# Two blocks' probability transposes side by side in an attention loop on one core

## Chip, core and metric

The kernel runs on one NeuronCore of a Trainium2 (trn2) chip. The metric is the device time of one execution in microseconds (us), and lower is better. Five engines work side by side: TensorE (PE), VectorE (DVE), ScalarE (ACT), GpSimd (POOL) and SyncE (SP), which issues the DMAs.

## What is computed

A two-layer decoder trunk for one sequence of 512 tokens, model width 1024, all in float32. Layer 0 mixes tokens by causal attention with forget gates, layer 1 by a short gated convolution. The part that matters here is the attention, for 16 heads of width 64:

```python
def one_block(args):                      # a block is 128 queries, against all keys
    qi, ci, start = args
    logits = jnp.einsum('bqhd,bkhd->bhqk', qi, k).astype(jnp.float32) * scale
    logits = logits + ci[..., :, None] - c_keys[:, :, None, :]
    ...
    logits = jnp.where(causal[None, None], logits, -jnp.inf)
    probs = jax.nn.softmax(logits, axis=-1)
    return jnp.einsum('bhqk,bkhd->bqhd', probs.astype(v.dtype), v)
```

Its result is gated by silu(z), projected, normalised and added to the residual; a gated per-layer embedding follows. Layer 1 has the same shape with the convolution in place of attention.

## The kernel before

Activations lie with features on partitions and the 512 tokens in the free dimension. A float32 product is made from three fast products of rounded parts (`w_hi` by `act_hi`, `w_hi` by `act_lo`, `w_lo` by `act_hi`, lines 1056 to 1058). Weights stream in as 128 x 1024 slots: SP loads `w_raw`, ACT rounds it to `w_hi` (`weight_hi`, L474), POOL subtracts to get `w_lo` (`weight_lo`, L416).

Attention goes by pairs of heads. The function `turn` on each engine works on two pairs at once: it *projects* q, k, v and z of pair m (four steps of 8 k-tiles), and it *attends* for pair m - 1. Turn 0 only projects, turns 1 to 7 do both (turn 1 stands alone, 2 to 7 are a hardware loop of two turns an iteration), turn 8 attends while PE begins the output projection. So eight turns attend. Each turn has 16 groups, g = 0 to 15. A group holds six projection matmuls of 512 columns (in turn 8 three), and around them PE does what the tables at lines 77 to 82 name. The order of every engine's instructions is written out by these tables; there is no scheduler.

A unit u = 0 to 7 is one head (u // 4) and one block of 128 queries (i = u % 4, which sees i + 1 blocks of keys). For a unit:

- `SCORE_AT`: PE makes the scores into `ps_sc[u % 2]` (L1140, L1142); DVE adds the bias and takes the negated maximum (`score_logits`, L779 to L781), into `logit[u % 4]`; ACT takes the exponential and its sum (`score_exp`, L534). DVE divides by the sum one group later (`normalise`, L788 and L790), and this raises `prob_ready`.
- `TRANSPOSE_AT`: PE transposes the i + 1 tiles of probabilities (L1065), after `prob_ready` and after the PSUM bank is free (`tr_free`). ACT rounds the bank into `pt_hi` (`pt_round`, L544), DVE subtracts to get `pt_lo` (`pt_rest`, L796), and that frees the bank. There are three banks, `ps_tr[(u + 1) % 3]`, so unit u takes the bank that unit u - 3 left. The transposes of v at g = 14 take bank 0.
- `PV_AT`: after the four units of a head, PE multiplies with v (L1172, L1173), once the last `pt_lo` is there. ACT and DVE add the halves (`head_half` L553, `head_sum` L802), from `SUM_AT`.

In the same groups DVE scales the projections out of PSUM (`scale`, L813), ACT and DVE split q and k (L574, L842, L580, L850). Within one group, each engine does its items in the order of its code: DVE scales, then `score_logits`, then `normalise` of the group before, then `pt_rest`, then q and k; ACT does `pt_round`, then `score_exp`, then the rest. The score of unit u must also wait until unit u - 4 has been transposed, since they share a `logit` buffer.

## Time and profile before

| | |
|---|---|
| time, median of 3 runs | 638.24 us (637.01 to 639.7) |
| the profiled execution's own time | 638.95 us |
| its span, first to last instruction | 637.2 us |
| busy: PE, PE weight loads, DVE, ACT, POOL | 98%, 81%, 61%, 51%, 47% |
| granted TensorE clock, mean | 1.00 of full speed |

The span is the stretch between the first and last instruction; the rest of the execution's time lies around it. The busy shares are averages over stages with different limits, so what a change in one stage is worth has to be read from that stage: attention's turns that attend fill the span from about 37 to 266 us. Matmuls are pipelined, so a matmul's duration overlaps the next one's; the cost of one is the distance from its start to the next start.

### The profile page before, as it was taken

What the parts mean: (1) busy time and instruction counts of PE and PEld (TensorE: products, weight loads), DVE (VectorE), ACT (ScalarE), POOL (GpSimd) and SP (SyncE); (2) the same over time, 40 slices, a digit from 0 to 9 for tenths busy, and PEclk for the clock granted to TensorE, in tenths of its full rate; (3) what the DMA queues carried; (4) which work ended last, traced back from release to release, by engine and by line L of the source; (5) the groups of instructions that cost most, each with busy time, mean ns of one, the idle gap of its engine ahead of it and who ended that gap; (6) DMA issues with size and microseconds to landing.
All of it is one profiled execution on the core that took longest, in us unless ns stands there. A gap on an engine that the chain in (4) does not pass through costs nothing.

```text
span 637.2 us, 9284 instructions
## 1 busy us (share of the span) xinstructions
PE 627.2 (98%) x2928; PEld 516.5 (81%) x2928; DVE 387.6 (61%) x779; ACT 326.1 (51%) x563; POOL 300.6 (47%) x404
## 2 busy tenths in 40 slices
PE   7999999999999999999999999999999999999997
PEld 4887888888888888888787888888888888887886
DVE  5648786787878697645968735342434343367864
ACT  7738566665656576565666633231222222466451
POOL 1876554636455465200357557546544742002470
PEclk9999999999999999999999999999999999999999
DMA  6363333333433333045103323323223331351031
GB/s 206 109 181 137 108 108 112 120 129 112 113 111 121 128 127 108 34 158 173 33 3 105 125 67 111 119 99 106 91 81 117 99 132 67 116 182 66 1 132 67
DMA packets 27161, 68.69 MB, mean 108 GB/s; under 512 B 3568, under 2 KB 10096, under 8 KB 27136
## 3 DMA queue, kind: packets, MB, share of 16 engines
q1 hardware_dynamic: 27136, 68.37, 33.3%
q8 instruction: 14, 0.23, 0.1%
q14 instruction: 11, 0.09, 0.0%
HBM read 66.23 MB, written 2.13 MB: 107 GB/s over the span
## 4 chain that ended last, share of the span: by engine, by line
PE 88%; DVE 3%; POOL 3%; issue 2%; ACT 2%; DMA 1%; SPq 0%; DVEq 0%; POOLq 0%
PE ps_pj L1056 25%; PE ps_pj L1058 24%; PE ps_pj L1057 24%; PE ps_tr L1065 3%; POOL w_lo L416 3%; PE ps_o L1173 2%; PE ps_o L1172 1%; PE ps_tr L1056 1%; PE ps_tr L1058 1%; PE ps_tr L1057 1%; PE ps_sc L1142 1%; PE ps_sc L1140 1%; DMA w_raw<-in_weights 1%; DVE pt_lo L796 1%; PE ps_o L1097 1%
## 5 line engine op out<-in xcount | busy, mean ns | idle before, releaser
L416 POOL TENSOR_TENSOR w_lo<-w_raw,w_hi 128x256 fp32r<-128x256 f32 x316 | 242.3, 800 | 131.6 <-ACT w_hi L474 131.4
L1056 PE MATMUL ps_pj<-act_hi,w_hi 128*128 128x512 f32 (+1 forms) x728 | 287.6, 395 | 0.8 <-issue 0.5
L1058 PE MATMUL ps_pj<-act_hi,w_lo 128*128 128x512 f32 (+1 forms) x728 | 282.5, 388 | 0.0
L1057 PE MATMUL ps_pj<-act_lo,w_hi 128*128 128x512 f32 (+1 forms) x728 | 282.2, 388 | 0.0
L1058 PEld LDWEIGHTS ps_pj<-act_hi,w_lo 128*128 128x128 f32 x728 | 136.7, 188 | 28.4
L1056 PEld LDWEIGHTS ps_pj<-act_hi,w_hi 128*128 128x128 f32 x728 | 136.9, 188 | 27.5 <-issue 2.7
L1057 PEld LDWEIGHTS ps_pj<-act_lo,w_hi 128*128 128x128 f32 x728 | 137.0, 188 | 24.6
L474 ACT CAST w_hi<-w_raw 128x1024 fp32r<-128x1024 f32 x96 | 100.5, 1048 | 91.1 <-DMA w_raw<-in_weights 68.6
L451 POOL TENSOR_TENSOR acc<-acc,sq 128x512 f32<-128x512 f32 x14 | 22.4, 1602 | 115.9 <-ACT sq L630 115.6
L424 POOL TENSOR_TENSOR bias<-bias,future 128x128 f32<-128x128 f32 x64 | 34.3, 567 | 69.8 <-DMA bias<-negc_scratch 69.8
L534 ACT ACTIVATE logit<-logit,nmax 128x128 f32<-128x128 f32 (+1 forms) x64 | 36.0, 563 | 44.6 <-DVE nmax L781 44.4
L913 DVE TENSOR_TENSOR w_lo<-w_raw,w_hi 128x1024 fp32r<-128x1024 f32 x17 | 20.8, 1225 | 25.1 <-ACT w_hi L474 25.1
L796 DVE TENSOR_TENSOR pt_lo<-ps_tr,pt_hi 128x128 fp32r<-128x128 f32 (+1 forms) x64 | 30.6, 481 | 8.1 <-ACT pt_hi L544 7.9
L790 DVE TENSOR_SCALAR logit<-logit,rrec 128x128 f32<-128x128 f32 (+1 forms) x64 | 33.3, 521 | 2.3
L781 DVE CUSTOM_DVE_ANT_0 logit<-ps_sc,bias 128x128 f32<-128x128 f32 (+1 forms) x64 | 31.1, 488 | 2.8 <-PE ps_tr L1065 1.3
L544 ACT CAST pt_hi<-ps_tr 128x128 fp32r<-128x128 f32 (+1 forms) x64 | 26.9, 424 | 6.6 <-PE ps_tr L1065 5.7
L1065 PE MATMUL ps_tr<-ident,logit 128*128 128x128 f32 x160 | 28.2, 274 | 1.1 <-DVE logit L790 1.1
L1033 DVE TENSOR_TENSOR cv_z<-ps_pj,rs 128x512 f32<-128x512 f32 x8 | 5.5, 691 | 38.1 <-PE ps_pj L1058 38.1
L1065 PEld LDWEIGHTS ps_tr<-ident,logit 128*128 128x128 f32 x160 | 20.6, 140 | 8.6 <-DVE logit L790 2.4
L1013 DVE TENSOR_TENSOR cv_w<-ps_pj,cv_c 128x512 f32<-128x512 f32 x8 | 5.5, 692 | 31.1 <-PE ps_pj L1058 31.1
L802 DVE TENSOR_TENSOR o_u<-ps_o,o_half 64x512 f32<-64x512 f32 x16 | 11.0, 688 | 21.9 <-ACT o_half L553 21.7
L842 DVE TENSOR_TENSOR q_lo<-scaled,q_hi 64x512 fp32r<-64x512 f32 x32 | 23.0, 718 | 1.9 <-ACT q_hi L574 1.5
(149 smaller groups left out, 748.3 us busy)
## 6 DMA issues: line engine op xcount, KB each, us to landing
w_raw<-in_weights SPq DMA_DIRECT2D x100, 512.0 KB, 3.4
bias<-negc_scratch SPq DMA_DIRECT2D x16, 256.0 KB, 7.4
bias<-negc_scratch SPq DMA_DIRECT2D x16, 192.0 KB, 6.2
xT<-in_xT SPq DMA_DIRECT2D x8, 256.0 KB, 4.0
bias<-negc_scratch SPq DMA_DIRECT2D x16, 128.0 KB, 4.9
out<-xT SPq DMA_DIRECT2D x7, 256.0 KB, 2.0
bias<-negc_scratch SPq DMA_DIRECT2D x16, 64.0 KB, 3.3
p_in<-in_pT SPq DMA_DIRECT2D x2, 512.0 KB, 4.6
```

Source lines behind the costliest of these rows:

```text
L416: last = nc.gpsimd.tensor_tensor(w_lo[place % RING][:, tiles], w_raw[stream(place) % RAW][:, tiles], w_hi[place % RING][:, tiles], ALU.sub ...
L424: nc.gpsimd.tensor_tensor(diagonal, diagonal, future[:], ALU.add).then_inc(bias_ready[h], 1)
L474: nc.scalar.copy(w_hi[place % RING][:], w_raw[position % RAW][:]).then_inc(w_hi_done, 1)
L534: nc.scalar.activation(logit[b][:, 0:n], logit[b][:, 0:n], ACT.Exp, scale=-1.0, bias=nmax[:, b:b + 1], accum_out=rsum[:, b:b + 1]).then_in ...
L544: nc.scalar.copy(causal(pt_hi, i), ps_tr[n % TR_BANKS][:, 0:(i + 1) * P].rearrange("p (k c) -> p k c", c=P)).then_inc(pt_hi_done, 1)
L781: nc.vector.tensor_tensor_reduce(out=logit[b][:, 0:n], in0=ps_sc[u % 2][:, 0:n], in1=bias[h][:, i, 0:n], scale=-1.0, scalar=3e38, op0=ALU. ...
L790: nc.vector.tensor_scalar(logit[b][:, 0:n], logit[b][:, 0:n], rrec[:, b:b + 1], None, ALU.mult).then_inc(prob_ready, 1)
L796: nc.vector.tensor_tensor(causal(pt_lo, i), ps_tr[n % TR_BANKS][:, 0:(i + 1) * P].rearrange("p (k c) -> p k c", c=P), causal(pt_hi, i), AL ...
L1056: nc.tensor.matmul(out, w_h, a[0][:, k, tokens], start=k == first, stop=False)
L1057: nc.tensor.matmul(out, w_h, a[1][:, k, tokens], start=False, stop=False)
L1058: end = nc.tensor.matmul(out, w_l, a[0][:, k, tokens], start=False, stop=k == last)
L1065: last = nc.tensor.transpose(ps_tr[n % TR_BANKS][:, t * P:(t + 1) * P], tile, ident[:])
```

## The change

One table and the three places that read it. Before, each unit is transposed in a group of its own: 3, 4, 5, 6 for the first head and 9, 10, 11, 12 for the second. Now units 0 and 1 are both transposed in group 4, units 2 and 3 in group 6, units 4 and 5 in group 10, units 6 and 7 in group 12. `pt_round` on ACT and `pt_rest` on DVE follow the same table. Nothing else changes.

```diff
--- before.py
+++ after.py
@@ -75,7 +75,7 @@
 ACT_G = [2 * KT, 5 * KT]
 
 SCORE_AT = {0: 0, 1: 1, 2: 2, 3: 3, 6: 4, 7: 5, 8: 6, 9: 7}
-TRANSPOSE_AT = {3: 0, 4: 1, 5: 2, 6: 3, 9: 4, 10: 5, 11: 6, 12: 7}
+TRANSPOSE_AT = {4: [0, 1], 6: [2, 3], 10: [4, 5], 12: [6, 7]}
 PV_AT = {8: 0, 13: 1}
 SUM_AT = {9: 0, 14: 1}
 WEIGHTS_AT = 2
@@ -557,8 +557,9 @@
                 b = m0 % 2
                 s = STEP_QKVZ + 4 * m0
                 for g in range(GROUPS):
-                    if attend and g in TRANSPOSE_AT:
-                        pt_round(TRANSPOSE_AT[g], m0, jj)
+                    if attend:
+                        for u in TRANSPOSE_AT.get(g, []):
+                            pt_round(u, m0, jj)
                     if attend and g in SCORE_AT:
                         score_exp(SCORE_AT[g], m0, jj)
                     if g == 1 and attend:
@@ -828,8 +829,9 @@
                         score_logits(SCORE_AT[g], m0, jj)
                     if attend and g - 1 in SCORE_AT:
                         normalise(SCORE_AT[g - 1], m0, jj)
-                    if attend and g in TRANSPOSE_AT:
-                        pt_rest(TRANSPOSE_AT[g], m0, jj)
+                    if attend:
+                        for u in TRANSPOSE_AT.get(g, []):
+                            pt_rest(u, m0, jj)
                     if g == 2 and attend:
 
                         dve.wait_ge(z_tanh_done, m)
@@ -1114,8 +1116,7 @@
                 for g in range(GROUPS):
                     j = g // 4
                     s = STEP_QKVZ + 4 * m0 + j
-                    if attend and g in TRANSPOSE_AT:
-                        u = TRANSPOSE_AT[g]
+                    for u in TRANSPOSE_AT.get(g, []) if attend else []:
                         pe.wait_ge(prob_ready, count(u + 1 - 8, 8, m0, jj))
                         wait(pe, tr_free[(USE_T + u) % TR_BANKS], tr_uses(USE_T + u, m0, jj))
                         transposes(USE_T + u, [logit[u % LOGIT_BUFS][:, k * P:(k + 1) * P] for k in range(u % TT + 1)])
```

On PE, in the second head of the first attention turn, groups 11 and 12 (`ps_tr0` to `ps_tr2` are the three banks; a line number of the change is two higher here). Before:

```order
L1065 MATMUL ps_tr1<-ident,logit2 128x128 [waits tr_free1,prob_ready]
L1065 MATMUL ps_tr1<-ident,logit2 128x128 x2
L1056 MATMUL ps_pj0<-act0_hi,w_hi2 128x512
L1057 MATMUL ps_pj0<-act0_lo,w_hi2 128x512
L1058 MATMUL ps_pj0<-act0_hi,w_lo2 128x512
L1056 MATMUL ps_pj0<-act0_hi,w_hi2 128x512
L1057 MATMUL ps_pj0<-act0_lo,w_hi2 128x512
L1058 MATMUL ps_pj0<-act0_hi,w_lo2 128x512
L1065 MATMUL ps_tr2<-ident,logit3 128x128 [waits tr_free2,prob_ready]
L1065 MATMUL ps_tr2<-ident,logit3 128x128 x3
L1056 MATMUL ps_pj1<-act0_hi,w_hi3 128x512 [waits pj_free1,w_ready]
```

and with the change:

```order
L1058 MATMUL ps_pj0<-act0_hi,w_hi2 128x512
L1059 MATMUL ps_pj0<-act0_lo,w_hi2 128x512
L1060 MATMUL ps_pj0<-act0_hi,w_lo2 128x512
L1058 MATMUL ps_pj0<-act0_hi,w_hi2 128x512
L1059 MATMUL ps_pj0<-act0_lo,w_hi2 128x512
L1060 MATMUL ps_pj0<-act0_hi,w_lo2 128x512
L1067 MATMUL ps_tr1<-ident,logit2 128x128 [waits tr_free1,prob_ready]
L1067 MATMUL ps_tr1<-ident,logit2 128x128 x2
L1067 MATMUL ps_tr2<-ident,logit3 128x128 [waits tr_free2,prob_ready]
L1067 MATMUL ps_tr2<-ident,logit3 128x128 x3
L1058 MATMUL ps_pj1<-act0_hi,w_hi3 128x512 [waits pj_free1,w_ready]
```

The three transposes of unit 6 have gone behind the six projection matmuls of group 11 and stand right ahead of the four of unit 7; the waits of each unit are kept.

On DVE, in the first turn of the loop, groups 3 to 5, first head. Before:

```order
L788 RECIPROCAL rrec<-rsum 128x1 [waits exp_done]
L790 TENSOR_SCALAR logit2<-logit2,rrec 128x384 [waits rec_done]
L796 TENSOR_TENSOR pt_lo<-ps_tr1,pt_hi 128x128 [waits pt_hi_done]
L812 REGISTER_ALU
L813 SCALAR_TENSOR_TENSOR scaled0<-ps_pj0,rs 128x512 [waits pj_done]
L788 RECIPROCAL rrec<-rsum 128x1 [waits exp_done]
L790 TENSOR_SCALAR logit3<-logit3,rrec 128x512 [waits rec_done]
L796 TENSOR_TENSOR pt_lo<-ps_tr2,pt_hi 128x2x128 [waits pt_hi_done]
```

and with the change:

```order
L789 RECIPROCAL rrec<-rsum 128x1 [waits exp_done]
L791 TENSOR_SCALAR logit2<-logit2,rrec 128x384 [waits rec_done]
L813 REGISTER_ALU
L814 SCALAR_TENSOR_TENSOR scaled0<-ps_pj0,rs 128x512 [waits pj_done]
L789 RECIPROCAL rrec<-rsum 128x1 [waits exp_done]
L791 TENSOR_SCALAR logit3<-logit3,rrec 128x512 [waits rec_done]
L797 TENSOR_TENSOR pt_lo<-ps_tr1,pt_hi 128x128 [waits pt_hi_done]
L797 TENSOR_TENSOR pt_lo<-ps_tr2,pt_hi 128x2x128 [waits pt_hi_done]
```

The `pt_lo` subtract of unit 0 (128x128) has moved from ahead of the scaling of q and the division of unit 3 (`logit3`) to behind both.

On ACT, in the last attention turn, groups 8 to 11, second head. Before:

```order
L534 ACTIVATE logit2,rsum<-logit2,nmax 128x384 [waits logit_ready]
L544 CAST pt_hi<-ps_tr2 128x128 [waits pv_done,tr_done]
L534 ACTIVATE logit3,rsum<-logit3,nmax 128x512 [waits logit_ready]
L553 COPY o_half<-ps_o 64x512 [waits o_free,pv_done]
L544 CAST pt_hi<-ps_tr0 128x2x128 [waits tr_done]
L544 CAST pt_hi<-ps_tr1 128x3x128 [waits tr_done]
```

and with the change:

```order
L534 ACTIVATE logit2,rsum<-logit2,nmax 128x384 [waits logit_ready]
L534 ACTIVATE logit3,rsum<-logit3,nmax 128x512 [waits logit_ready]
L553 COPY o_half<-ps_o 64x512 [waits o_free,pv_done]
L544 CAST pt_hi<-ps_tr2 128x128 [waits pv_done,tr_done]
L544 CAST pt_hi<-ps_tr0 128x2x128 [waits tr_done]
L544 CAST pt_hi<-ps_tr1 128x3x128 [waits tr_done]
```

The cast of unit 4 (128x128) has moved behind the exponential of unit 7 (`logit3`) and the copy of the first head's half.

## Rows read from the trace of the kernel before

**Rows 1.** The page, busy us of TensorE over the span (share, instructions)

```profile
PE 627.2 (98%) x2928; PEld 516.5 (81%) x2928; DVE 387.6 (61%) x779; ACT 326.1 (51%) x563; POOL 300.6 (47%) x404
```

**Rows 2.** The page, the chain that ended last, by engine

```profile
PE 88%; DVE 3%; POOL 3%; issue 2%; ACT 2%; DMA 1%; SPq 0%; DVEq 0%; POOLq 0%
```

**Rows 3.** Windows: one loop turn (m = 4), under its heads of columns

```profile
core 0: us, PE busy (x) PEld busy (x) DVE busy (x) ACT busy (x) POOL busy (x), PEclk, DMA share, GB/s
...
127.00:156.70 29.70, 29.70 (x154) 24.99 (x154) 22.95 (x65) 18.65 (x41) 16.32 (x25) 1.00 0.38 115
```

**Rows 4.** Timeline of PE in that turn: start us, us, engine, line, operation, count

```profile
134.62 0.27 PE L1065 MATMUL ps_tr<-ident,logit 128*128 128x128 f32 x1
134.65 0.47 PE L1140 MATMUL ps_sc<-k_st,q_hi 128*128 128x512 f32 x1
134.96 0.39 PE L1142 MATMUL ps_sc<-k_st,q_lo 128*128 128x512 f32 x1
...
139.90 0.60 PE L1065 MATMUL ps_tr<-ident,logit 128*128 128x128 f32 x4
...
151.79 0.60 PE L1065 MATMUL ps_tr<-ident,logit 128*128 128x128 f32 x4
152.14 0.48 PE L1056 MATMUL ps_pj<-act_hi,w_hi 128*128 128x512 f32 x1
152.46 0.39 PE L1057 MATMUL ps_pj<-act_lo,w_hi 128*128 128x512 f32 x1
152.69 0.40 PE L1058 MATMUL ps_pj<-act_hi,w_lo 128*128 128x512 f32 x1
...
154.97 0.39 PE L1172 MATMUL ps_o<-pt_hi,v_st 128*128 128x512 f32 x1
```

**Rows 5.** Timelines of VectorE (DVE) and ScalarE (ACT) in that turn

```profile
136.95 0.28 DVE L796 TENSOR_TENSOR pt_lo<-ps_tr,pt_hi 128x128 fp32r<-128x128 f32 x1
137.15 0.68 DVE L813 SCALAR_TENSOR_TENSOR scaled<-ps_pj,rs 128x512 f32<-128x512 f32 x1
...
137.93 0.69 DVE L790 TENSOR_SCALAR logit<-logit,rrec 128x512 f32<-128x512 f32 x1
...
153.47 0.67 DVE L796 TENSOR_TENSOR pt_lo<-ps_tr,pt_hi 128x512 fp32r<-128x512 f32 x1
...
149.34 0.58 ACT L553 COPY o_half<-ps_o 64x512 f32<-64x512 f32 x1
```

**Rows 6.** Timelines of PE, DVE and ACT in the first attention turn

```profile
48.86 0.40 PE L1058 MATMUL ps_pj<-act_hi,w_lo 128*128 128x512 f32 x1
50.08 0.66 PE L1065 MATMUL ps_tr<-ident,logit 128*128 128x128 f32 x4 [0.82 <-DVE logit L790]
...
65.06 0.39 PE L1058 MATMUL ps_pj<-act_hi,w_lo 128*128 128x512 f32 x1
65.63 0.50 PE L1172 MATMUL ps_o<-pt_hi,v_st 128*128 128x512 f32 x1 [0.18 <-DVE pt_lo L796]
...
49.42 0.60 DVE L790 TENSOR_SCALAR logit<-logit,rrec 128x512 f32<-128x512 f32 x1
...
64.90 0.67 DVE L796 TENSOR_TENSOR pt_lo<-ps_tr,pt_hi 128x512 fp32r<-128x512 f32 x1
...
47.19 1.05 ACT L474 CAST w_hi<-w_raw 128x1024 fp32r<-128x1024 f32 x1 [3.26 <-DMA w_raw<-in_weights]
```

**Rows 7.** Timelines of PE, DVE and ACT in the last attention turn

```profile
254.03 0.55 PE L1065 MATMUL ps_tr<-ident,logit 128*128 128x128 f32 x3 [0.24 <-DVE logit L790]
...
265.19 0.50 PE L1172 MATMUL ps_o<-pt_hi,v_st 128*128 128x512 f32 x1 [0.28 <-DVE pt_lo L796]
...
264.00 1.14 DVE L796 TENSOR_TENSOR pt_lo<-ps_tr,pt_hi 128x384 fp32r<-128x384 f32 x2
...
260.00 0.27 ACT L544 CAST pt_hi<-ps_tr 128x128 fp32r<-128x128 f32 x1 [0.58 <-PE ps_tr L1065]
...
262.05 0.58 ACT L553 COPY o_half<-ps_o 64x512 f32<-64x512 f32 x1
```

## The prediction

> **What bounds the kernel now.** I read the shares first, then the chain of waits, the stages, and last the single instructions around the transposes. TensorE (PE) is busy for 627.2 of 637.2 us [rows 1], and the chain that ended last is 88% PE [rows 2]. One turn of the attention loop takes 29.7 us and has PE busy for all of it at a granted clock of 1.00, while VectorE (DVE) works 22.95 us and ScalarE (ACT) 18.65 us [rows 3]. So in the six loop turns (m = 2 to 7) only two things can change the time: the work that PE does in a turn, and a new wait of PE. The two turns around the loop differ. In the first attention turn (m = 1) PE idles before two of its steps [rows 6], in the last one (m = 8, where a group has three projection matmuls in place of six) again [rows 7]. That is all that the change touches: some 230 us of the span, and about 1.8 us of PE waits in it.
>
> **What the change does to PE's own work.** In each of the 8 turns that attend, units 0, 2, 4 and 6 are transposed one group later (3 to 4, 5 to 6, 9 to 10, 11 to 12) and then stand right ahead of units 1, 3, 5 and 7. No instruction is added or removed: 160 transposes before and after. Eight separate bursts of 1, 2, 3, 4, 1, 2, 3, 4 become bursts of 3, 7, 3 and 7.
>
> What does a burst cost? Take the start of the burst to the start of the second matmul behind it, and subtract one plain step of 0.23 us (152.46 to 152.69). One transpose: 134.62 to 134.96 is 0.34, less 0.23 leaves 0.11 us. Four transposes: 151.79 to 152.46 is 0.67, less 0.23 leaves 0.44 us [rows 4]. That is 0.11 us for each transpose, with nothing left over for the burst as such. By this 3 + 7 costs 1.10 us against 0.11 + 0.22 + 0.33 + 0.44 = 1.10 us: **nothing is gained or lost**. The matmul behind a burst does take longer to its next start (152.14 to 152.46 is 0.32 us, 0.09 over a plain step), which looks like a price per burst; but the burst's own first transpose is cheap by as much (134.62 to 134.65 is 0.03 us), and the two cancel. A run of seven is not in the trace, so its price is bounded: if the 0.09 us were saved at each of the 4 x 8 = 32 merges, 2.9 us would go; if instead PE stalled for 0.05 us at the semaphore wait that now stands between two short transposes, 1.6 us would come. I take zero for both: the linear cost speaks against the first, and at 134.65 a scores matmul that has waits of its own starts 0.03 us behind a single transpose, with no stall [rows 4], which speaks against the second.
>
> **New waits in a loop turn.** Unit u goes to PSUM bank (u + 1) mod 3, and needs its probabilities (`prob_ready`) and a free bank (`tr_free`, released by the `pt_lo` subtract of unit u - 3). In the turn at 127 us:
> - PE reaches group 4 about 0.11 us earlier (unit 0 is gone from group 3) and leaves it at the old time. Unit 1 has long been ready; unit 0 more so.
> - DVE: `pt_lo` of unit 0 stood at 136.95, ahead of the scaling of q (137.15) and the normalising of unit 3 (137.93, 0.69 us) [rows 5]. Now it stands behind both. Normalising of unit 2 was over by then, at 137.0; scaling fills 0.6 to 137.6, normalising 3 takes to about 138.4, then `pt_lo` 0 takes 0.28 to **138.7**. Unit 3 needs that bank. PE gets to unit 3 at 139.90 [rows 4], as before, since the same work lies ahead of it. Slack 1.2 us, where it was 2.7.
> - Group 10 is the same picture: unit 7 takes unit 4's bank. `pt_hi` 4 on ACT is now behind the exponential of unit 7 and the copy of head 0, which ran from 149.34 for 0.58 us [rows 5]. Cast and subtract of unit 4, 0.27 and 0.28 us, follow: `pt_lo` 4 ends at about 150.5. Unit 7 started at 151.79 [rows 4] and keeps that time. Slack 1.3 us.
> - The second head's product with V starts at 154.97 [rows 4], and its last `pt_lo` began at 153.47 and took 0.67 us, to 154.14 [rows 5]: slack 0.8 us. Now `pt_lo` 6 comes behind the scaling of v, `pt_lo` 7 follows it, and the end stays within 0.1 us of 154.1, as the last unit is transposed when it was. The first head's product with V has more room.
> - The scores of unit 4 reuse the buffer of unit 0, whose transpose still ends 3 us earlier. The weight casts on ACT in groups 2, 6, 10 and 14 keep their places to within 0.5 us, so the DMA queue and GpSimd's (POOL's) subtracts behind them have no new wait; POOL's stream has no instruction moved.
>
> So a loop turn stays at 29.7 us: **0.0 us in six turns.**
>
> **The first attention turn.** ACT is held by a late weight load until 47.19 + 1.05 = 48.24. PE finished group 5 at 48.86 + 0.23 = 49.09 and started unit 3 at 50.08, 0.99 us lost, released by the normalising of unit 3 (49.42, 0.60 us, to 50.02) [rows 6]. DVE did `pt_lo` 0 ahead of that; now ACT goes to the exponential of unit 3 first and DVE scales q while it waits, so normalising 3 ends near 49.63, an estimate from these durations. But `pt_lo` 0 is then late next: 49.63 + 0.28 is 49.9, and unit 3 needs its bank. So it starts near 49.95: 0.13 us gained, not 0.45. Behind it, V's product of the second head would have started at 65.06 + 0.23 = 65.29 and did at 65.63, behind a `pt_lo` of 64.90 + 0.67 [rows 6]. I find the chain there some 0.5 us earlier, so the wait goes and the turn ends 0.13 + 0.34 = **0.47 us earlier**. Ends: 0.1 us later, or 0.99 + 0.34 = 1.3 us earlier if both waits vanished.
>
> **The last turn.** PE is idle 0.24 us ahead of unit 2 and 0.28 us ahead of the last V product [rows 7]. The first only moves: PE reaches unit 3 early, and waits for `pt_lo` 0 behind normalising 3 to about 255.1, when unit 3 started before as well. In the second head `pt_hi` 4 was cast at 260.00, after 0.58 us in which ACT idled; now it comes behind the copy of head 0 (262.05 + 0.58), and its `pt_lo`, 0.28 us, is done in the chain that ended at 264.00 + 1.14 [rows 7]. Less the 0.11 us by which the scores of unit 7 come earlier, that is **0.17 us later**. Ends: 0.5 earlier (both waits gone), 0.6 later (two such subtracts in the chain).
>
> **Sum.** 0.0 - 0.47 + 0.17 = -0.3 us. The profiled execution took 638.95 us, of which 637.2 is the span: it would be 638.65. The median of the three runs is 638.24, 0.7 below the profiled one, so the forecast is **637.9 us**. Less than 0.5% (3.2 us) can't be told from no change in a measurement of this kernel, whose own three runs lie 2.7 us apart.
>
> **Rivals.**
> - **Merged bursts are cheaper (gain).** 32 merges at 0.09 us: 637.9 - 2.9 = 635.0, just over 0.5%. For it: the 0.32 us step behind each burst. Against it: 1 and 4 transposes cost 0.11 and 0.44 us. Chance 0.04.
> - **Slower: unit 3 waits for its bank in every turn.** `pt_lo` 0 is now behind two more DVE instructions, and `pt_lo` 4 behind two more on ACT. It decides once `pt_lo` 0 ends after 139.90, 1.2 us later than I place it. Price: what unit 3 lost in the first turn, 0.99 us, times 6 = 5.9 us, 643.8 us. For it: the first turn shows DVE and ACT a full microsecond late when a weight load is late. Against it: in the loop ACT had the exponential of unit 3 out by the time DVE wanted it, and slack remains. Chance 0.04.
> - **A stall inside the burst**, 0.05 us x 32: 639.5 us. Chance 0.06.
> - **The clock falls behind a run of seven.** If those transposes counted as idleness and the clock went from 2.4 to 1.2 GHz from a burst to the end of its group, each of the 16 bursts of seven would take 0.77 + 6 x 0.23 = 2.15 us more, 34 us in all: 672 us. Bursts of four left the granted clock at 1.00 in the whole turn [rows 3]. Chance 0.01. The Trainium skill, TensorE: Matmul & The Clock Gate, Part 4: PE-mode transpose, says that a transpose does not count as PE work for the clock gate, which is the rule that speaks against this change; by it the time would be this rival's 672 us. No run of the kernel before shows a clock below full in the loop, though 24 of each turn's PE instructions are such transposes.
>
> **How the numbers follow.** No change in the loop and small shifts around it: 0.85. With the burst stall (0.06) that is 0.91 within 0.5%; faster 0.04; slower 0.05 with the two slow rivals. The range takes in the spread of the runs (about 1.5 us either way for a median of three against another), the ends of the two edge turns and the burst stall: 636.1 to 639.8.
>
> **What would show it.** Right: the bursts of seven span about 0.77 us; a loop turn is 29.7 us with PE busy throughout; `pt_lo` 0 ends some 1 us ahead of unit 3; unit 3 of the first turn waits for a `pt_lo`, not for a normalising. Wrong: idle time of PE ahead of unit 3 or 7 in the loop turns, a loop turn over 29.8 or under 29.6 us, a granted clock below 1.00, or a burst of seven that costs other than 0.77 us.

## The result, and the profile after

| | before | with the change |
|---|---|---|
| median of the runs taken with the result | 638.12 us (16 runs, 636.69 to 640.51) | 639.69 us (16 runs, 638.02 to 641.77) |
| ratio, with its 95% interval | | 1.0024 [1.0013, 1.0036] |
| the profiled execution's own time, its span | 638.95, 637.2 us | 639.36, 637.6 us |

The changed kernel is slower by 1.6 us, a quarter of a per cent. That lies within the 0.5% that the prediction called no change and within its range, but the interval excludes 1, and the prediction had the sign the other way: 0.3 us faster.

The busy times of the page after, and four groups of its fifth part (line, engine, operation, count, then busy us and mean ns of one, then the idle time ahead of them):

```profile
PE 627.4 (98%) x2928; PEld 517.7 (81%) x2928; DVE 397.2 (62%) x779; ACT 325.1 (51%) x563; POOL 304.8 (48%) x404
...
L416 POOL TENSOR_TENSOR w_lo<-w_raw,w_hi 128x256 fp32r<-128x256 f32 x316 | 248.9, 820 | 118.7 <-ACT w_hi L474 118.6
...
L844 DVE TENSOR_TENSOR q_lo<-scaled,q_hi 64x512 fp32r<-64x512 f32 x32 | 30.7, 961 | 2.2 <-ACT q_hi L575 1.5
...
L1067 PE MATMUL ps_tr<-ident,logit 128*128 128x128 f32 x160 | 23.2, 273 | 1.7 <-DVE pt_lo L797 1.7
```

and three of the same groups on the page of before, where the line numbers are up to two lower:

```profile
L416 POOL TENSOR_TENSOR w_lo<-w_raw,w_hi 128x256 fp32r<-128x256 f32 x316 | 242.3, 800 | 131.6 <-ACT w_hi L474 131.4
...
L842 DVE TENSOR_TENSOR q_lo<-scaled,q_hi 64x512 fp32r<-64x512 f32 x32 | 23.0, 718 | 1.9 <-ACT q_hi L574 1.5
L1065 PE MATMUL ps_tr<-ident,logit 128*128 128x128 f32 x160 | 28.2, 274 | 1.1 <-DVE logit L790 1.1
```

Instruction counts are the same and PE is 0.2 us busier [rows 1]. What stands out is VectorE: 9.6 us more work for the same 779 instructions, 7.7 us of it in the 32 `q_lo` subtracts, which nobody moved in the code. A single transpose lasts what it did (273 ns against 274), and the idle time of PE ahead of the transposes has gone from 1.1 us, behind normalising, to 1.7 us, behind `pt_lo`.

**The loop turns.** The same stretch as in [rows 3], under the same columns:

```profile
127.00:156.70 29.70, 29.70 (x154) 25.12 (x153) 24.45 (x65) 18.50 (x40) 16.05 (x25) 1.00 0.33 113
```

PE is busy throughout and the granted clock is 1.00, as before. DVE works 24.45 us where it worked 22.95. The timeline of PE in that turn, a burst of three and the two of seven [rows 4]:

```profile
136.21 0.49 PE L1067 MATMUL ps_tr<-ident,logit 128*128 128x128 f32 x3
136.46 0.48 PE L1058 MATMUL ps_pj<-act_hi,w_hi 128*128 128x512 f32 x1
136.77 0.39 PE L1059 MATMUL ps_pj<-act_lo,w_hi 128*128 128x512 f32 x1
...
139.30 0.93 PE L1067 MATMUL ps_tr<-ident,logit 128*128 128x128 f32 x7
...
151.22 0.93 PE L1067 MATMUL ps_tr<-ident,logit 128*128 128x128 f32 x7
```

By the rule of the prediction the burst of three costs 136.77 - 136.21 - 0.23 = 0.33 us, 0.11 for each transpose. The second matmul behind the burst that began at 151.22 starts at 152.21, so seven cost 0.99 - 0.23 = 0.76 us, against 0.77 worked out. From one V transpose of g = 14 to that of the next turn it is 29.75 or 29.76 us in each of the six loop turns, against 29.72 in five of six before. So a loop turn costs 0.03 us more, some 0.2 us over six.

DVE, ACT and POOL around the first burst of seven [rows 5]:

```profile
137.43 1.02 DVE L791 TENSOR_SCALAR logit<-logit,rrec 128x512 f32<-128x512 f32 x1
137.43 3.92 POOL L416 TENSOR_TENSOR w_lo<-w_raw,w_hi 128x256 fp32r<-128x256 f32 x4
138.38 0.61 DVE L797 TENSOR_TENSOR pt_lo<-ps_tr,pt_hi 128x128 fp32r<-128x128 f32 x2
138.91 1.84 DVE L844 TENSOR_TENSOR q_lo<-scaled,q_hi 64x512 fp32r<-64x512 f32 x2
```

`pt_lo` of unit 0 is the first of the two at 138.38, ends near 138.7 as placed, and PE comes for the bank past 139.6 (139.30 and three transposes of 0.11 us): a new wait has not formed. In the timeline of before:

```profile
136.77 3.15 POOL L416 TENSOR_TENSOR w_lo<-w_raw,w_hi 128x256 fp32r<-128x256 f32 x4
...
139.65 0.56 DVE L796 TENSOR_TENSOR pt_lo<-ps_tr,pt_hi 128x384 fp32r<-128x384 f32 x1 [0.70 <-ACT pt_hi L544]
...
140.12 1.37 DVE L842 TENSOR_TENSOR q_lo<-scaled,q_hi 64x512 fp32r<-64x512 f32 x2
```

There the `pt_lo` of unit 2 stood ahead of `q_lo` and waited 0.70 us for its cast. Now that it has moved to group 6 with unit 3, `q_lo` starts 1.2 us earlier, at 138.91, while POOL is in the middle of its four `w_lo` subtracts. Its two parts take 1.84 us where they took 1.37, and the four of `w_lo` 3.92 where they took 3.15.

**The first attention turn** [rows 6]:

```profile
46.89 1.05 ACT L474 CAST w_hi<-w_raw 128x1024 fp32r<-128x1024 f32 x1 [2.96 <-DMA w_raw<-in_weights]
...
48.68 0.16 DVE L789 RECIPROCAL rrec<-rsum 128x1 f32<-128x1 f32 x1 [1.78 <-ACT logit L534]
48.88 0.84 DVE L791 TENSOR_SCALAR logit<-logit,rrec 128x512 f32<-128x512 f32 x1
49.65 0.61 DVE L797 TENSOR_TENSOR pt_lo<-ps_tr,pt_hi 128x128 fp32r<-128x128 f32 x2
50.07 0.63 PE L1067 MATMUL ps_tr<-ident,logit 128*128 128x128 f32 x4 [0.86 <-DVE pt_lo L797]
...
53.50 1.84 DVE L844 TENSOR_TENSOR q_lo<-scaled,q_hi 64x512 fp32r<-64x512 f32 x2
54.02 3.31 POOL L416 TENSOR_TENSOR w_lo<-w_raw,w_hi 128x256 fp32r<-128x256 f32 x4 [2.49 <-ACT w_hi L474]
55.40 0.06 DVE L780 MEMSET gap<- 128x1 f32 x1
...
65.38 0.50 PE L1173 MATMUL ps_o<-pt_hi,v_st 128*128 128x512 f32 x1
```

Unit 3 waits for `pt_lo` 0 and no longer for its normalising, as said. But it starts at 50.07 where it started at 50.08, though the late weight's cast came 0.30 us earlier here (46.89 against 47.19). Its normalising begins earlier behind that cast (48.88 - 46.89 = 1.99 us against 2.23), but takes 0.84 us in place of 0.60 [rows 6] and so ends no earlier, 2.83 us behind the cast in both. Further on, the same place in the turn of before:

```profile
53.93 1.39 DVE L842 TENSOR_TENSOR q_lo<-scaled,q_hi 64x512 fp32r<-64x512 f32 x2
...
54.85 3.17 POOL L416 TENSOR_TENSOR w_lo<-w_raw,w_hi 128x256 fp32r<-128x256 f32 x4 [3.55 <-ACT w_hi L474]
55.38 0.06 DVE L779 MEMSET gap<- 128x1 f32 x1
```

Here the second head's `q_lo` starts 0.43 us earlier with the change (53.50 against 53.93), takes 0.45 us longer (1.84 against 1.39), and what follows it on DVE, the bias of unit 5's scores, starts at 55.40 against 55.38. The lead is spent. POOL's subtracts begin earlier too, 54.02 - 46.89 = 7.13 us behind the cast against 54.85 - 47.19 = 7.66, because ScalarE's cast of that weight comes 0.53 us earlier. With the change they begin ahead of the second part of `q_lo`, and before, behind it.

**The last turn** [rows 7]:

```profile
254.87 0.61 DVE L797 TENSOR_TENSOR pt_lo<-ps_tr,pt_hi 128x128 fp32r<-128x128 f32 x2
255.30 0.63 PE L1067 MATMUL ps_tr<-ident,logit 128*128 128x128 f32 x4 [0.60 <-DVE pt_lo L797]
...
262.77 1.04 ACT L544 CAST pt_hi<-ps_tr 128x128 fp32r<-128x128 f32 x3
263.07 0.70 DVE L797 TENSOR_TENSOR pt_lo<-ps_tr,pt_hi 128x128 fp32r<-128x128 f32 x2 [0.21 <-ACT pt_hi L544]
263.50 0.63 PE L1067 MATMUL ps_tr<-ident,logit 128*128 128x128 f32 x4 [0.21 <-DVE pt_lo L797]
264.28 1.20 DVE L797 TENSOR_TENSOR pt_lo<-ps_tr,pt_hi 128x384 fp32r<-128x384 f32 x2
265.53 0.50 PE L1173 MATMUL ps_o<-pt_hi,v_st 128*128 128x512 f32 x1
```

PE is idle 0.60 + 0.21 = 0.81 us ahead of units 3 and 7, where it was idle 0.24 + 0.28 = 0.52. The last V product starts at 265.53 against 265.19, in a turn that began 0.13 us earlier (245.23 against 245.36), so up to there this turn lost 0.47 us.

### The profile page after: what moved, and what is told of

It is laid out like the page before. It is cut to its first block, busy times and chain, and to the rows that moved or that the text cites. A ratio compares the mean times of both kernels' runs of the same rounds, so it can differ in the third digit from the quotient of the medians.

```text
span 637.6 us, 9287 instructions
## 1 busy us (share of the span) xinstructions
PE 627.4 (98%) x2928; PEld 517.7 (81%) x2928; DVE 397.2 (62%) x779; ACT 325.1 (51%) x563; POOL 304.8 (48%) x404
## 4 chain that ended last, share of the span: by engine, by line
PE 59%; POOL 21%; issue 17%; ACT 1%; DVE 1%; DMA 1%; POOLq 0%; SPq 0%; DVEq 0%; ACTq 0%
PE ps_pj L1058 17%; PE ps_pj L1060 17%; PE ps_pj L1059 17%; POOL w_lo L416 17%; POOL bias L424 4%; PE ps_tr L1058 1%; PE ps_tr L1060 1%; PE ps_tr L1059 1%; PE ps_o L1099 1%; DMA f_raw<-in_f_weights 1%; ACT act_hi L491 0%; PE ps_sc L1060 0%; PE ps_sc L1059 0%; PE ps_sc L1058 0%; PE ps_o L1073 0%
## 5 line engine op out<-in xcount | busy, mean ns | idle before, releaser
L416 POOL TENSOR_TENSOR w_lo<-w_raw,w_hi 128x256 fp32r<-128x256 f32 x316 | 248.9, 820 | 118.7 <-ACT w_hi L474 118.6
L424 POOL TENSOR_TENSOR bias<-bias,future 128x128 f32<-128x128 f32 x64 | 32.0, 531 | 79.2 <-DMA bias<-negc_scratch 79.2
L791 DVE TENSOR_SCALAR logit<-logit,rrec 128x128 f32<-128x128 f32 (+1 forms) x64 | 31.7, 495 | 2.3
L844 DVE TENSOR_TENSOR q_lo<-scaled,q_hi 64x512 fp32r<-64x512 f32 x32 | 30.7, 961 | 2.2 <-ACT q_hi L575 1.5
L797 DVE TENSOR_TENSOR pt_lo<-ps_tr,pt_hi 128x128 fp32r<-128x128 f32 (+1 forms) x64 | 28.8, 482 | 1.7 <-ACT pt_hi L544 1.7
L544 ACT CAST pt_hi<-ps_tr 128x128 fp32r<-128x128 f32 (+1 forms) x64 | 24.8, 426 | 5.4 <-PE ps_tr L1067 5.1
L1067 PE MATMUL ps_tr<-ident,logit 128*128 128x128 f32 x160 | 23.2, 273 | 1.7 <-DVE pt_lo L797 1.7
```

The costliest lines, as they stand in the source:

```text
L416: last = nc.gpsimd.tensor_tensor(w_lo[place % RING][:, tiles], w_raw[stream(place) % RAW][:, tiles], w_hi[place % RING][:, tiles], ALU.sub ...
L424: nc.gpsimd.tensor_tensor(diagonal, diagonal, future[:], ALU.add).then_inc(bias_ready[h], 1)
L791: nc.vector.tensor_scalar(logit[b][:, 0:n], logit[b][:, 0:n], rrec[:, b:b + 1], None, ALU.mult).then_inc(prob_ready, 1)
L797: nc.vector.tensor_tensor(causal(pt_lo, i), ps_tr[n % TR_BANKS][:, 0:(i + 1) * P].rearrange("p (k c) -> p k c", c=P), causal(pt_hi, i), AL ...
L844: last = nc.vector.tensor_tensor(q_lo[b][h][r * DH:r * DH + DH, :], scaled[0][part, :], q_hi[b][h][part, :], ALU.subtract)
L1067: last = nc.tensor.transpose(ps_tr[n % TR_BANKS][:, t * P:(t + 1) * P], tile, ident[:])
```

## The experiments

After the result three theories stood. One: the small terms, wrongly sized, above all waits for a late `pt_lo` in the first and last turn. The second: a granted clock that falls in some executions because of the bursts. The third: a difference between the executions that no single profile shows. Seven kernels take the table by turn: `TRANSPOSE_AT` becomes a dict of tables, and the three places read `TRANSPOSE_AT[m0].get(g, [])`, where `m0` is 1 for the first attention turn, 2 and 3 for the loop turns, 8 for the last. With

```diff
+TOGETHER = {4: [0, 1], 6: [2, 3], 10: [4, 5], 12: [6, 7]}
+APART = {3: [0], 4: [1], 5: [2], 6: [3], 9: [4], 10: [5], 11: [6], 12: [7]}
```

the diffs below show one line each. All ratios are to runs of the kernel before on the same chip. The columns from the traces are the length of the first turn, the sum of the six loop turns and the last turn (from the last V transpose of g = 14 to the first matmul behind attention). They are sums over records, worked out from each kernel's timeline of PE. Each numbered kernel ran 12 times. The ratio compares all the runs and is not the quotient of the two medians: that would be 1.0007 for e4 and 1.0015 for e8.

| kernel | median us (runs) | before | ratio [95%] | first turn | loop, 6 turns | last turn |
|---|---|---|---|---|---|---|
| kernel before (profile shown ahead) | | | | 31.30 | 178.40 | 21.15 |
| the change (profile above) | 639.69 (16) | 638.12 | 1.0024 [1.0013, 1.0036] | 31.03 | 178.52 | 21.63 |
| e1, the change again | 639.47 (12) | 638.23 | 1.0014 [1.0000, 1.0029] | 30.56 | 178.52 | 21.38 |
| e2, together in the loop only | 638.77 | 638.23 | 1.0006 [0.9992, 1.0020] | 30.65 | 178.52 | 21.57 |
| e3, together in the edge turns only | 638.79 | 638.23 | 1.0003 [0.9991, 1.0016] | 30.74 | 178.35 | 21.63 |
| e4, before again | 638.68 (12) | 638.23 | 1.0000 [0.9986, 1.0013] | 30.50 | 178.35 | 20.98 |
| e5, apart in the last turn | 638.55 | 637.98 | 1.0006 [0.9989, 1.0024] | 31.06 | 178.53 | 21.04 |
| e6, units 4 and 5 apart | 639.11 | 637.98 | 1.0020 [1.0004, 1.0036] | 31.04 | 178.48 | 21.35 |
| e7, waits moved in the first turn | 639.65 | 637.98 | 1.0022 [1.0004, 1.0039] | 29.08 | 179.70 | 21.43 |
| e8, together in the last turn only | 639.17 | 638.20 | 1.0003 [0.9984, 1.0022] | 29.77 | 178.32 | 21.45 |
| e9, last turn, first head only | 638.38 (12) | 638.20 | 1.0004 [0.9988, 1.0019] | 29.77 | 178.32 | 21.20 |
| e10, last turn, second head only | 638.12 | 638.20 | 1.0001 [0.9983, 1.0018] | 30.99 | 178.32 | 21.10 |

### e1: the change once more

No edit.

> The changed kernel once more, for the granted clock of every execution. Theory A (edge turns): the loss is in the last attention turn, where units 3 and 7 wait for their PSUM bank; the profile shows PE idle some 0.6 and 0.2 us ahead of them, the clock is 1.00 as before, and the time is 0.2 to 0.4 us above the kernel before. Theory B (clock): part of the executions shows a mean clock below 0.998, and those are the slow ones, 640.5 us and more, while the kernel before shows none such. Theory C (runs of the kernel before and after differ in something that no single profile shows): again +1.0 to +2.0 us in the median, clocks alike.

Measured: 639.47 us, ratio 1.0014 [1.0000, 1.0029], with the loop turns exactly as in the first profile. The loss repeats, though this interval only just reaches 1; the two ratios are 0.14% and 0.24%. The median is 1.2 us above, with clocks alike, which is what the third theory asked for and more than the first allowed (0.2 to 0.4 us). Of the 12 executions 3 had a mean granted clock below 0.9985; of the 35 runs of the kernel before, 11 had. The clock varies from one execution to the next, but no more with the change than without it.

### e4: the kernel before once more

No edit; it says what a difference of nothing looks like.

> The kernel before as a candidate of its own, for the noise of the comparison and the clocks of its executions: 0.0 us within 0.7 us. Theory B wants no execution below 0.998 here.

Measured: 1.0000 [0.9986, 1.0013], though its median is 0.45 us above that of the 35 runs beside it. Its first turn took 30.50 us where the profile shown ahead has 31.30. So a single trace's first turn cannot be compared with another's as it stands. And 4 of its 12 executions had the lower clock.

### e2: together in the loop turns only

```diff
+TRANSPOSE_AT = {0: {}, 1: APART, 2: TOGETHER, 3: TOGETHER, 8: APART}
```

> Units are transposed together in the six loop turns alone; the first and the last attention turn keep the order of before. Theory A: +0.2 us against the kernel before (0.035 us in each loop turn, from the transpose of unit 4 that no longer stands behind V's product), and no wait of PE for pt_lo in the last turn ahead of unit 3. Theory B: the same clock losses as the whole change, +1.5 us. Theory C, if it lies in the loop: +1.0 to +1.5 us.

Measured: 1.0006 [0.9992, 1.0020]. The loop turns sum to 178.52 us, to the hundredth what they take with the change, and 0.17 more than in e4: this part of the loss is the loop's own. The last turn, which is written as before, took 21.57 us, no less than with the change. Its timelines of DVE and PE have a reason:

```profile
246.17 1.30 DVE L863 SCALAR_TENSOR_TENSOR o_u<-o_u,z_silu 128x512 f32<-128x512 f32 x1
...
253.69 0.55 PE L1069 MATMUL ps_tr<-ident,logit 128*128 128x128 f32 x3 [0.24 <-DVE logit L793]
```

POOL was at its `w_lo` subtracts from 241.31 to 246.92. In e8 they were over at 245.07 and this multiplication, at 245.34, took 0.69 us. Everything on DVE behind it is late by as much, and PE idles ahead of unit 2. The last turn thus has a spread of its own in the traces, which this run shows to be as large as the effect looked for. The loop's +0.2 us and a last turn without a wait ahead of unit 3 came as the first theory had them.

### e3: together in the first and last turn only

```diff
+TRANSPOSE_AT = {0: {}, 1: TOGETHER, 2: APART, 3: APART, 8: TOGETHER}
```

> The opposite: together in the first and the last attention turn alone, apart in the six loop turns. Theory A: +0.1 to +0.3 us against before (about -0.25 in the first turn, +0.45 in the last). Theory B: no clock loss, so +0.2 us. If the edge turns hold the 1.5 us of the median: +1.2 us or more.

Measured: 1.0003 [0.9991, 1.0016]; loop 178.35 us as in e4, last turn 21.63 us as with the change. So the lengthened loop turn goes with the loop's tables. The last turn is long here, where it is together, and in e2, where it is apart, so these two runs do not say what its own table costs. By time alone neither half can be told from nothing.

### e5: apart in the last turn

```diff
+TRANSPOSE_AT = {0: {}, 1: TOGETHER, 2: TOGETHER, 3: TOGETHER, 8: APART}
```

> Together everywhere but in the last attention turn. Theory A (the last turn waits for banks): PE waits there for unit 2's normalising and for the last pt_lo as before, not for pt_lo of units 0 and 4; the last turn, from the v transposes of turn 7 to the first product into ps_tr, is 21.0 to 21.2 us where the change had 21.4 to 21.6, and the time falls from +1.3 to about +0.8 us against before. Rival (the loss is spread over the run by something else): the last turn gets no shorter than 21.4 us.

Measured: 1.0006 [0.9989, 1.0024], last turn 21.04 us, which is back at the 20.98 and 21.15 of e4 and before. Two other kernels with this turn apart are far above that, e2 (21.57) and e7 (21.43). With this one turn undone the ratio falls from 1.0024 or 1.0014 to 1.0006; the intervals overlap, so that is a hint and no more. Its trace also holds a stretch at half clock, at the very start, which is told of below.

### e8, e9, e10: together in the last turn only, both heads or one

```diff
 e8
+TRANSPOSE_AT = {0: {}, 1: APART, 2: APART, 3: APART, 8: TOGETHER}
 e9: 8 is
+LAST = {4: [0, 1], 6: [2, 3], 9: [4], 10: [5], 11: [6], 12: [7]}
 e10: 8 is
+LAST = {3: [0], 4: [1], 5: [2], 6: [3], 10: [4, 5], 12: [6, 7]}
```

> Together in the last attention turn alone, apart in turns 1 to 7. Theory A (the last turn holds most of the loss): the last turn is 21.4 to 21.6 us where e4 had 20.98 and the profile of before 21.15, turns 2 to 7 take 178.35 us as before, and the time is 0.5 to 0.9 us above before. Rival D (the last turn suffers from the phase that POOL and the DMAs reach in the loop turns, not from its own order): 21.0 to 21.2 us here, and no loss.

> In the last turn only the first head's units are together (0, 1 and 2, 3). If the wait for pt_lo 0 ahead of unit 3 is what costs: the last turn is 0.2 us or more longer than in e4 and the time rises by 0.2 to 0.5 us. If the second head makes up for it, because its V product waits for the DVE chain in any case: 21.0 to 21.1 us.

> In the last turn only the second head's units are together (4, 5 and 6, 7). My working of the prediction says +0.17 us: the cast and subtract of unit 4 come into the chain behind the exponential of unit 7. If that chain is longer than I took it (the change's profile has unit 7 wait for pt_lo 4 until 263.50, and the last V product wait behind it): +0.3 to +0.4 us, the last turn at 21.3 to 21.4 us.

Measured: last turn 21.45 us in e8, 21.20 in e9, 21.10 in e10, against 20.98 in e4, so 0.5 for both heads, 0.2 for the first and 0.1 for the second by itself. The first head costs what was expected of it, and the second about what the prediction's own working gave it (+0.17). The times are 1.0003, 1.0004 and 1.0001, none of which can be told from 1, so the 0.5 to 0.9 us expected of e8 was not seen in time. The idle times of PE say where it goes. In e8:

```profile
253.67 0.63 PE L1069 MATMUL ps_tr<-ident,logit 128*128 128x128 f32 x4 [0.45 <-DVE pt_lo L799]
```

In e9, where the second head is as before:

```profile
252.58 0.61 DVE L799 TENSOR_TENSOR pt_lo<-ps_tr,pt_hi 128x128 fp32r<-128x128 f32 x2
253.00 0.63 PE L1069 MATMUL ps_tr<-ident,logit 128*128 128x128 f32 x4 [0.37 <-DVE pt_lo L799]
...
263.09 0.50 PE L1175 MATMUL ps_o<-pt_hi,v_st 128*128 128x512 f32 x1 [0.29 <-DVE pt_lo L799]
```

and in e4, with both heads as before:

```profile
252.44 0.28 DVE L796 TENSOR_TENSOR pt_lo<-ps_tr,pt_hi 128x128 fp32r<-128x128 f32 x1
...
263.77 0.51 PE L1172 MATMUL ps_o<-pt_hi,v_st 128*128 128x512 f32 x1 [0.29 <-DVE pt_lo L796]
```

Unit 3 waits 0.34 to 0.64 us for `pt_lo` 0 in each kernel with the first head together. Apart, PE reaches units 2 and 3 with at most 0.30 us of idling in all (e7; 0.24 in before and e2), in e4 and e10 with none. In the second head the wait changes its place, from the V product (0.28 to 0.29) to unit 7 (0.21 to 0.22).

What makes single traces of this turn stray is how long DVE's normalising and the multiplication at its start last. Unit 3's normalising in e1, and in e7:

```profile
253.62 0.49 DVE L791 TENSOR_SCALAR logit<-logit,rrec 128x512 f32<-128x512 f32 x1
```

```profile
256.28 3.00 POOL L418 TENSOR_TENSOR w_lo<-w_raw,w_hi 128x256 fp32r<-128x256 f32 x4
...
256.34 0.96 DVE L793 TENSOR_SCALAR logit<-logit,rrec 128x512 f32<-128x512 f32 x1
```

In e7 it began while POOL was in the first of these subtracts. Four traces have the multiplication at 0.69 to 0.70 us and the normalising of units 2 and 3 at 0.42 to 0.43 and 0.49: e4, e9, e10 and e1. They compare like with like: 20.98 us apart, 21.20 with the first head together, 21.10 with the second, 21.38 with both. So the last turn's own price is 0.40 us, of which 0.22 and 0.12 show in the heads alone.

### e6: units 4 and 5 apart in every turn

In the loop, groups 9 to 12 seemed to carry the 0.03 us of a turn, and the single transpose of unit 4 used to stand ahead of a scores matmul, the place where it cost least.

```diff
-TRANSPOSE_AT = {4: [0, 1], 6: [2, 3], 10: [4, 5], 12: [6, 7]}
+TRANSPOSE_AT = {4: [0, 1], 6: [2, 3], 9: [4], 10: [5], 12: [6, 7]}
```

> Units 4 and 5 back in groups 9 and 10, the other pairs together. Theory (unit 4 is cheap only right behind V's product, whose short matmul leaves the next weight load exposed): a loop turn is 29.72 us again, not 29.755, although the two other merges, to bursts of seven and of three, remain. Rival (a burst of seven has a price): 29.74 to 29.76 us stays. Also in the last turn PE no longer waits for pt_lo 4 ahead of unit 7 (0.2 us), and starts that unit 0.4 to 0.6 us earlier relative to the v transposes.

Measured: 1.0020 [1.0004, 1.0036], 178.48 us in the loop, 0.007 us less per turn than the change. That theory fell: unit 4's place carries 7 of some 29 ns. In the last turn the wait ahead of unit 7 went, as expected, but the V product then waited 0.30 us, and the turn took 21.35 us. Group by group (mean of the loop turns, change less e4) the difference is -35 ns over groups 2 to 5, +8 in group 6, +24 over 8 to 11, -11 in 12 and +44 over 13 to 15. No one place carries it, and what it is made of stays open.

### e7: the transposes apart, and two waits of the first turn given more room

An attempt at a kernel that beats both. In the first turn unit 3 goes from group 6 to 7, and the second V product from group 13 to 14.

```diff
+FIRST = {3: [0], 4: [1], 5: [2], 7: [3], 9: [4], 10: [5], 11: [6], 12: [7]}
+TRANSPOSE_AT = {0: {}, 1: FIRST, 2: APART, 3: APART, 8: APART}
...
+                    at = {8: 0, 14: 1} if m0 == 1 else PV_AT
```

> Apart as before, but in the first attention turn alone unit 3 is transposed in group 7 and the second head's product with V stands at group 14, so that the two waits of PE for a late ACT (0.99 and 0.44 us in the profile of before) are covered by projection matmuls. If the loss there is PE's order and not missing work: the first turn (v transposes of turn 0 to those of turn 1) shrinks from 30.5 to 31.3 us to about 29.8, and the span by 0.7 to 1.4 us against before. Rival (the wait only moves into the second turn, since DVE and ACT stay late): the second turn grows by as much, and nothing is gained.

Measured: 1.0022 [1.0004, 1.0039], slower. As the V product now stands behind the V transposes, the first two turns have to be taken together: 60.18 us, against 60.25 in e4, 60.40 in e2, 61.10 in the profile shown ahead and 59.49 in e8 and e9. PE gained nothing there beyond that spread, so the 0.7 to 1.4 us hoped for did not come. The profiled execution is long for another reason, which the windows at its start show (the column before the last two is the granted clock):

```profile
8.00:12.00 4.00, 2.79 (x6) 0.77 (x6) 3.65 (x6) 4.00 (x8) 0.00 (x0) 0.67 1.00 386
12.00:16.00 4.00, 3.79 (x7) 1.97 (x8) 3.41 (x6) 3.96 (x7) 0.00 (x0) 0.50 0.10 39
16.00:20.00 4.00, 4.00 (x13) 2.02 (x13) 0.56 (x1) 0.89 (x2) 2.79 (x4) 0.97 0.02 8
```

In the kernel before the same three windows are at 1.00:

```profile
8.00:12.00 4.00, 2.37 (x8) 0.81 (x7) 3.65 (x6) 4.00 (x8) 0.00 (x0) 1.00 0.97 366
12.00:16.00 4.00, 4.00 (x14) 1.97 (x13) 2.26 (x4) 2.89 (x6) 1.04 (x2) 1.00 0.02 9
```

That is ahead of the first instruction that any of these kernels changes, so it says nothing of the edit. It is not the whole of e7's loss: over the executions whose mean clock was 0.999 or more, e7 took 638.95 us (7 runs) against 637.90 (25 runs of before). What the rest is stays open. As no unit is together in e7, a ratio of 1.002 from 12 runs is to be read with care.

## Why the prediction was wrong, step by step

**PE's own work: right.** Seven transposes cost 0.76 us (0.77 said), three 0.33, and the loop turn grew by 0.03 us where 0.0 was said. Neither a gain of 0.09 us per merge nor a stall of 0.05 us is there: in the six loop turns these would have been -2.2 and +1.2 us, and +0.17 was measured (178.52 in the change, e1 and e2 against 178.35 in e3 and e4; before has 178.40). The two rivals built on them fell.

**No new wait in the loop: right.** PE is busy for all of a loop turn. `pt_lo` 0 ended where it was placed, with about 1 us to spare. The slower rival, unit 3 waiting for its bank in every turn, fell in the loop. What the step left out is that `q_lo`, no longer behind the `pt_lo` of unit 2, would start earlier and run beside POOL. In the loop there is slack to pay for that. It also held that the weight casts on ACT keep their places to within 0.5 us and that nothing follows from them; in the first turn one came 0.53 us earlier, and POOL's subtracts with it.

**The first turn: this step failed.** It said that unit 3 would gain 0.13 us, and then: "I find the chain there some 0.5 us earlier, so the wait goes and the turn ends 0.13 + 0.34 = 0.47 us earlier". The first half has the right releaser, `pt_lo` in place of normalising, but the gain is not there. Counted from the cast of the late weight, unit 3 starts 3.18 to 3.20 us behind it in the five kernels with this turn together (the change, e1, e3, e5, e6). In before, e2 and e10, with it apart, it is 2.89 to 2.90, and in e4 3.22. So where 0.13 us was to be gained, 0.3 were lost in three comparisons of four. The prediction let the normalising of unit 3 end 0.39 us earlier. It began 0.24 us earlier and ended where it had ended, 2.84 us behind the cast: in all twelve traces this instruction ends 0.28 to 0.29 us behind the end of the POOL subtract under way when it began. In e4 POOL was 0.3 us late, and so were the normalising and unit 3. The second half is where the sign was lost. The end of the second head's last `pt_lo` lies 18.44, 18.46, 18.44, 18.63 and 18.50 us behind that cast in the change, e1, e3, e5 and e6, and 18.39, 18.19, 18.19 and 18.23 in before, e4, e2 and e10, where the first turn is apart. So the chain is about 0.25 us *longer* where I had 0.5 shorter. The V product starts 0.05 us behind that end in all nine but e4, where PE itself comes later, so the wait did not go and the turn is longer by as much.

The rows above show the place. At the second head's `q_lo` the chain was still ahead: 53.50 - 46.89 = 6.61 us behind the cast, against 53.93 - 47.19 = 6.74, the 0.13 us of the prediction. At the bias of unit 5 behind it, 8.51 against 8.19, it is 0.32 us late, since that `q_lo` took 0.45 us longer beside POOL's `w_lo`, which had itself come 0.53 us earlier. The copies repeat it: 6.61 and 8.51 us in e1, 6.76 and 8.21 in e4. From there on the two chains run alike. I had moved instructions along DVE's order with the durations that they had in their old places. No kernel took POOL's work away to show by itself that it lengthens `q_lo`; the last section has what twelve traces say of it.

The same numbers show why the traces gave no clean answer. The length of the first turn is set above all by when its weight load lands. If the cast that waits for it starts 9.7 us after the turn's beginning, the turn takes 29.77 us (e8, e9); at 10.85 it takes 30.50 (e4), at 11.53 31.30 (before). A spread of 1.5 us comes from the load, and the forecast took a profile with the load at its latest.

**The last turn: the mechanism was right, the size was not.** PE waits for `pt_lo` 0 and for `pt_lo` 4 as said. The term was +0.17 us, and the four traces that compare like with like make it +0.40 (e1 against e4). Over all of them the turn took 21.38 to 21.63 us together (the change, e1, e3, e8) and 20.98 to 21.57 apart (before, e2, e4, e5, e7), 0.3 between the means. I had let the first head come out even, with unit 3 at about 255.1. In the profile after it stands at 255.30, in a turn that began 0.13 us earlier, and e9, with the first head alone, measures +0.22: that is the part that was missing. The second head alone (e10) measures +0.12, near the 0.17 worked out for it.

**The clock: right that it would not fall.** With 24 of its PE instructions transposes, in bursts of seven, the loop turn has a granted clock of 1.00. The share of executions with a lower mean clock is 5 in 16 and 3 in 12 with the change, and 11 in 35, 4 in 12, 4 in 29 and 8 in 29 without it. The Trainium skill, TensorE: Matmul & The Clock Gate, Part 4: PE-mode transpose, says that a transpose does not count as PE work for the clock gate. The 672 us that the prediction named beside that rule did not come.

**The sum.** The steps as measured give 0.25 + 0.17 + 0.40, some 0.8 us, in place of 0.0 - 0.47 + 0.17. The medians say 1.6 us (change) and 1.2 us (e1), the ratios 1.5 and 0.9 us. Over the executions whose clock stayed at or above 0.999 the medians are 639.28 (11 runs) and 639.51 (9), against 638.12 (24 runs of before beside e1): 1.2 to 1.4 us. Some 0.1 to 0.8 us are thus accounted for by no term. They are of the size of the intervals, and no experiment here pins them down. Undoing the last turn (e5) or keeping only one half (e2, e3) brings the ratio to 1.0006 or less, which fits terms that add up, none of which is measurable alone; but e7, with no unit together, has 1.0022, so the times do not prove it.

Where e7 and the others were to show a kernel that beats both, none did. The kernel before stays the best measured.

## What to carry to other kernels

When instructions are moved on an engine with slack, look at what the gap that they leave lets start early, and at what runs on the neighbouring engine at that moment: durations read in the old place need not hold in the new one. In this kernel the merged bursts of transposes cost TensorE 0.03 us in a turn of 29.7. The larger price lay with the last user of a small ring of banks, and with a neighbour engine, and it was paid in the turns at the edges of the loop, where TensorE has to wait for them. An effect of 0.2% needs a part-by-part comparison of stages in several traces, and even these only bound it, since one late load moves a stage by more.

## What the runs showed of the hardware

**VectorE beside GpSimd.** The one line of `q_lo` in the view by tile (minimum, median and maximum in ns, then the first and last start) of the change and e2:

```profile
L844 DVE TENSOR_TENSOR q_lo<-scaled,q_hi x32: 684/1129/1167, 24.5 to 232.0; 64x512 fp32r<-64x512 f32 x32
```

```profile
L846 DVE TENSOR_TENSOR q_lo<-scaled,q_hi x32: 672/1126/1224, 24.3 to 231.5; 64x512 fp32r<-64x512 f32 x32
```

and of before, where the loop turns are apart:

```profile
L842 DVE TENSOR_TENSOR q_lo<-scaled,q_hi x32: 673/686/1136, 24.5 to 232.7; 64x512 fp32r<-64x512 f32 x32
```

The median is 1.13 us in the kernels with the first head together in the loop (the change, e1, e2, e5, e6) and 0.69 us in all the others. So the place of one small subtract on DVE sets it. In before 21 of the 32 ran with no `w_lo` beside them; with the change all 32 ran beside one. What decides is which engine began first. Of the 384 `q_lo` subtracts in the twelve traces, 145 have nothing of POOL beside them and take 0.67 to 0.69 us. Another 84 began before POOL's instruction and take 0.69 as well. The other 155 began while one of POOL's was under way; they take 1.13 us in the median and end 0.54 to 0.65 us behind the end of POOL's. The scaling out of PSUM, with one input in SBUF, takes 0.65 to 0.69 us in all 384 cases, beside POOL or not. `q_lo` has two inputs in SBUF, while POOL's subtract reads SBUF as well. The Trainium skill, SBUF — State Buffer, Who interferes with whom, says that a DVE instruction with two SBUF inputs contends with a GpSimd instruction that reads SBUF. By that rule, the trace agrees: 1.13 us against 0.69. `w_lo` pays too, 820 ns against 800 in the mean of all. Normalising, with its 128 x 512 input and output in SBUF, was held up as well: 0.49 us undisturbed and 0.96 in e7, beside POOL.

**The clock at the start.** In e7 PE idles 1.65 us for a late `act_lo` before 8.55 us, and the granted clock is then 0.67, 0.50 and 0.97 of full in the windows shown, the lower of its two levels, 1.2 GHz, for all of the middle one. In e5 the two windows from 8 to 16 us have 0.79 and 0.78. The first step of projection starts at 19.09 and 17.63 us, against 16.22 in the profile of the change. So 1.4 and 2.9 us of these two executions were lost there, to PE's waits and the lower clock together, before attention begins, one in a kernel with most of the change (e5) and one in a kernel without it (e7).
